# Reordering the fill work and two VectorE steps in the head-pair loop of a fused two-block kernel on one Trainium2 core

## The chip, the cores and the metric

The kernel runs on one core of one Trainium2 chip, everything in fp32. The metric is the device time of one execution in microseconds, lower is better. Before the change the median of three runs is 2681.64 us (2676.53 to 2688.52). The profiled execution is the one of 2681.64 us; its span from the first to the last instruction is 2679.8 us.

## The reference, cut to what matters

The reference is a stack of two model blocks over 256 latent tokens and 256 context tokens. The change lies in the first mixer only, an RWKV-7 layer over 32 heads of width 64, run forwards and backwards:

```python
def rwkv7_mixer(hx, hc, p, v_first_x, v_first_c, ctx_out):
    rx, kx, vx, gx, kkx, wlx, alx, v_first_x = rwkv7_prepare(hx, grid_shift(hx), p, v_first_x)
    ...
    for z in range(2):
        dx, kdx, ax = rwkv7_direction(kx, wlx, alx, p, z)
        yc_z, s_ctx = rwkv7_scan(rc, dc, kdc, vc, kkc, ac, s0, z == 1)
        yx_z, _ = rwkv7_scan(rx, dx, kdx, vx, kkx, ax, s_ctx, z == 1)
        yx = yx + yx_z
        bx = bx + jnp.sum(rx * kdx * r_k, axis=-1, keepdims=True) * vx

def step(s, inp):
    r_t, w_t, k_t, v_t, a_t, b_t = inp
    sa = jnp.einsum('bhvk,bhk->bhv', s, a_t)
    s = s * w_t[:, :, None, :] + sa[..., None] * b_t[:, :, None, :] + v_t[..., None] * k_t[:, :, None, :]
    return s, jnp.einsum('bhvk,bhk->bhv', s, r_t)
```

## The kernel before, in words

The 32 heads are worked through as 16 pairs (`KE`), two heads to the 128 partitions, one pair after the other. All five engines run one long hand-written program each (`pairs_pe`, `pairs_act`, `pairs_dve`, `pairs_pool` and the loads on SyncE), tied by semaphores that each count one kind of event. Each engine works its own list strictly in the written order.

For pair `i` the 512 tokens are cut into 8 chunks of 64. Within a chunk the recurrence becomes a triangular system, whose inverse is grown by doubling over five levels. TensorE's own work for the pair is, in order:

- `first_blocks(i, z)` (L697, L703) for each direction z, `full_blocks(i, z)` (L714), and between them `low(i+1, z)` (L544), the decay and rate products of the next pair;
- for levels 1 to 5: `below(l)` (L736), whose result VectorE masks (`mask_level`, L1167), then `grow(i, l)` (L751, L757 at level 5), whose result VectorE adds (`add_level`, L1174 and L1180) and turns (`turn_inverse`, L1189 and L1193) for the next level;
- `seen_values` (L773) at level 5, two solves in `solve` (L792), `transitions` (L807, L813), `own_states` and `own_reads` (L822, L832);
- a chain of seven state steps: `advance` (L841), which VectorE (L1219) and ScalarE (L1024) scale into the next state, and `read_states` (L852) from the fourth step on.

Between these, TensorE does fill work out of the generator `between(i)`: the transposes of this pair's keys (L605) and reads (L616), and the projections of the next pair, `m = i + 1`: eight key pieces of 512 columns (L553), the output transposes of the pair before (`turn_out`, L624), the bonus sums (`bonus_weights`, L633), sixteen value pieces (L572), the norm of the keys (`norm`, L561, after the seventh value piece), eight read pieces and eight gate pieces (L585, L594). `fill(part, columns)` takes from the generator until so many columns are done. Each piece reports its size as it is done, so the order of the pieces is fixed and only the places at which they are cut move. The sizes are the constants `FILL_...`, one per place. What is left of the generator after the state chain is done then.

Two waits inside the fill matter here. The first value piece of pair m waits for `affine` of pair i-1, two VectorE steps (L1242, L1244) on the output transposes. `norm(m)` waits for `sq_out`, the squared keys of GpSimd:

```python
    def norm(m):
        pe.wait_ge(s["k_out"], m + 1)
        pe.wait_ge(s["sq_out"], m + 1)
```

GpSimd's list for pair i is: `add_eye` twice, `gate`, `decay_before(m)` (L1355, waits for VectorE's first scan), `place_values`, `normalise(i-1)`, `decay_after(m)` (L1359, waits for `dif`, that is for VectorE's `difference(m)`, L1108), `gated(i-1)` (L1425, waits for `affine`), `squares(m)` (L1367 and L1369, gives `sq_out`), and then the directed keys.

VectorE's list for pair i is: `centre(i-1)`, `start_inverse` (L1149) and `mask_context` (L1155) for each direction, `mask_tokens` (L1162) for each direction, then the five levels, with `variance` and `scan(m, 0)` in the first, `scan(m, 1)` and `difference(m)` in the second, `affine(i-1)` and the copy of the bonus sums (L1250) in the third; after them `floor(m)` (L1112), the packing of the next pair's operands, and the state steps.

Of the kernel before, what the change touches and what calls it, by code (L numbers as in the profile page):

```python
# [142 lines left out]
def oth(p):  # L143
    return 64 - 64 * p
# [275 lines left out]
LAST = 5  # L420
FILL_MASKS = 1000
FILL_BELOW = (0, 1000, 1000, 1000, 1100, 500)
FILL_GROWN = (0, 1200, 800, 800, 800, 800)
FILL_SEEN = 500
FILL_SOLVED = 500
FILL_MOVES = 500
FILL_STATES = 512

# [96 lines left out]
def pairs_pe(pe, R, W, S, s, Z):  # L525
# [110 lines left out]
    def second_bank(i):  # L636
        if i + 1 < KE:
            pe.wait_ge(rate[1], i + 2)
        else:
            pe.wait_ge(s["g_out"], KE)  # L640

    def between(i):
        m = i + 1
        ahead = m < KE
        keys = key_pieces(m) if ahead else iter(())
        key = lambda: 512 if next(keys, None if not ahead else 1) is None else 0
        for z in range(2):
            for half in range(2):
                turn_keys(i, z, half)
                yield 290  # L650
            yield key()
        yield key()
        turn_reads(i)
        yield 640
        for _ in range(3):
            yield key()
        if i:
            second_bank(i)
            turn_out(i - 1)
            yield 290  # L660
        for _ in keys:
            yield 512
        bonus_weights(i)
        yield 250
        if not ahead:
            return
        if not i:
            second_bank(i)
        for n, _ in enumerate(value_pieces(m)):
            yield 290  # L670
            if n == 6:
                norm(m)
                yield 512
        for _ in read_pieces(m):
            yield 256

    def fill(part, columns):
        for done in part:
            columns -= done
            if columns <= 0:  # L680
                return

    def first_blocks(i, z):
        bank = 6 if z else 2
        pe.wait_ge(packed[z], 4 * (i + 1))
        if i:
            if z:
                pe.wait_ge(m_out[1], i)
                pe.wait_ge(q_out[1], i)
            else:  # L690
                pe.wait_ge(h_out[0], 7 * i)
                pe.wait_ge(h_out[1], 7 * i)
        for j in range(4):
            for p in range(2):
                a, ch = oth(p), chunk_of(j, p)
                for h in range(2):
                    pe.matmul(ps[a:a + 64, bank + h, 256 + 64 * j:320 + 64 * j], W.ar[rows(h), z, ch, a:a + 64],  # L697
                              W.bk[rows(h), z, ch, a:a + 64], start=True, stop=True)
        for cc in range(4):
            a = oth(cc % 2)  # L700
            for g in range(2):
                for h in range(2):
                    mm = pe.matmul(ps[rows(g), bank + h, 64 * cc:64 * cc + 64], W.bk[rows(h), z, 4 + cc, rows(g)],  # L703
                                   W.ar[rows(h), z, 4 + cc, a:a + 64], start=True, stop=True)
        mm.then_inc(Z("nc_done")[z], 1)
# [69 lines left out]
                        if (j, h, p) == (3, 1, 1):  # L775
                            mm.then_inc(Z("x0_done")[z], 1)

    def solve(i, part):
        for z in range(2):
            pe.wait_ge(u_out[z], 6 * (i + 1))  # L780
        for n, right, done in ((0, W.AT, Z("wa_done")), (1, W.X0, Z("wu_done"))):
            if n:
                fill(part, FILL_SOLVED)
                for z in range(2):
                    pe.wait_ge(x0_out[z], i + 1)
            for j in range(4):
                for h in range(2):
                    for p in range(2):
                        a = oth(p)
                        for z in range(2):  # L790
                            g, q = solved_in(z, p), 4 * h + j
                            mm = pe.matmul(ps[a:a + 64, 2 + 2 * z + n, q * 64:q * 64 + 64], W.U[g:g + 64, z, q, :], right[g:g + 64, z, q, :],  # L792
                                           start=True, stop=True)
                            if (j, h, p) == (3, 1, 1):
                                mm.then_inc(done[z], 1)
# [75 lines left out]
    for i in range(KE):  # L871
        part = between(i)
        first_blocks(i, 0)
        if i + 1 < KE:
            low(i + 1, 0)
        first_blocks(i, 1)
        full_blocks(i, 0)
        if i + 1 < KE:
            low(i + 1, 1)
        full_blocks(i, 1)  # L880
        fill(part, FILL_MASKS)
        for z in range(2):
            pe.wait_ge(eye_out[z], i + 1)
            pe.wait_ge(cm_out[z], i + 1)
            pe.wait_ge(xm_out[z], 2 * (i + 1))
        for l in range(1, LAST + 1):
            if l > 1:
                for z in range(2):
                    pe.wait_ge(t_out[z], (LAST - 1) * i + l - 1)
            below(l)  # L890
            if l == LAST:
                fill(part, FILL_SEEN)
                seen_values(i)
            fill(part, FILL_BELOW[l])
            grow(i, l)
            fill(part, FILL_GROWN[l])
        solve(i, part)
        fill(part, FILL_SOLVED)
        transitions(i, 0)
        fill(part, FILL_MOVES)  # L900
        own_states(i, 0)
        transitions(i, 1)
        fill(part, FILL_MOVES)
        own_states(i, 1)
        for z in range(2):
            own_reads(i, z)
        fill(part, FILL_MOVES)
        for n in range(1, NCH):
            for z in range(2):
                if n < NCH - 1:  # L910
                    advance(i, z, n)
                if n >= 4:
                    mm = read_states(i, z, n)
            if n < NCH - 1:
                fill(part, FILL_STATES)
        mm.then_inc(s["ysum_done"], 1)
        for _ in part:
            pass
# [171 lines left out]
def pairs_dve(dve, R, W, s, Z):  # L1090
# [53 lines left out]
    def start_inverse(i, z):  # L1144
        b = 6 if z else 2
        dve.wait_ge(Z("nc_done")[z], i + 1)
        src = ps[:, b:b + 2, 256:512].rearrange("p b (j n) -> p b j n", n=64)
        mask = W.mask0[:, z, :].unsqueeze(1).unsqueeze(1).broadcast_to([P, 2, 4, 64])
        dve.tensor_tensor(W.T[:, z].rearrange("p (h j) n -> p h j n", h=2), src, mask, ALU.mult).then_inc(Z("t0m")[z], 1)  # L1149

    def mask_context(i, z):
        b = 6 if z else 2
        src = ps[:, b:b + 2, 0:256].rearrange("p b (j n) -> p b j n", n=64)
        mask = W.masks[:, z, 0, 64:128].unsqueeze(1).unsqueeze(1).broadcast_to([P, 2, 4, 64])
        dve.tensor_tensor(W.Ac[:, z], src, mask, ALU.mult).then_inc(Z("cm_out")[z], 1)  # L1155
# [116 lines left out]
    for i in range(KE):  # L1272
        m = i + 1
        ahead = m < KE
        if i:
            centre(i - 1)
        for z in range(2):
            start_inverse(i, z)
            mask_context(i, z)
        mask_tokens(i, 0)  # L1280
        mask_tokens(i, 1)
        for l in range(1, LAST + 1):
            turn_inverse(i, l)
            for z in range(2):
                mask_level(i, z, l)
            if l == 1:
                if i:
                    variance(i - 1)
                if ahead:
                    scan(m, 0)  # L1290
            if l == 2 and ahead:
                scan(m, 1)
                difference(m)
            if l == 3:
                if i:
                    affine(i - 1)
                bonus_weights(i)
            for z in range(2):
                add_level(i, z, l)
        if ahead:  # L1300
            floor(m)
            pack_keys(m, 0)
        if ahead:
            unit_keys(m)
        for z in range(2):
            weights(i, z)
        moves(i, 0)
        queries(i, 0)
        if ahead:
            pack_keys(m, 1)  # L1310
        moves(i, 1)
        state(i, 0)
        queries(i, 1)
        for n in range(1, 7):
            state(i, n)
            if ahead:
                if n == 1:
                    pack_rates(m, 0)
                if n == 2:
                    pack_units(m, 0)  # L1320
                if n == 3:
                    pack_rates(m, 1)
                if n == 4:
                    pack_reads(m, 0)
                if n == 5:
                    pack_units(m, 1)
        if ahead:
            pack_reads(m, 1)
# [1802 lines left out]
```

## Time and profile before

| | |
|---|---|
| median of 3 runs | 2681.64 us |
| profiled execution, time and span | 2681.64 us, 2679.8 us |
| TensorE matmul busy | 2547.5 us, 95% |
| VectorE busy | 1149.5 us, 43% |
| ScalarE, GpSimd busy | 653.5 us, 398.1 us |
| mean granted TensorE clock | 0.989 of full |

The profile's page gives for each engine the time in which it ran an instruction, and a chain of waits that ended last. A row of the time line gives the start and the length of a run of equal instructions in microseconds; where runs of one engine overlap, the pipelined tail of the first is counted in its length, so the start of the next row tells better when the issue of the first was over. Square brackets give the idle time before a row and who ended it. One matmul in fp32 leaves two records.

### The profile page before, as it was taken

What the parts mean: (1) busy time and instruction counts of PE and PEld (TensorE: products, weight loads), DVE (VectorE), ACT (ScalarE), POOL (GpSimd) and SP (SyncE); (2) the same over time, 40 slices, a digit from 0 to 9 for tenths busy, and PEclk for the clock granted to TensorE, in tenths of its full rate; (3) what the DMA queues carried; (4) which work ended last, traced back from release to release, by engine and by line L of the source; (5) the groups of instructions that cost most, each with busy time, mean ns of one, the idle gap of its engine ahead of it and who ended that gap; (6) DMA issues with size and microseconds to landing.
All of it is one profiled execution on the core that took longest, in us unless ns stands there. A gap on an engine that the chain in (4) does not pass through costs nothing.

```text
span 2679.8 us, 66305 instructions
## 1 busy us (share of the span) xinstructions
PE 2547.5 (95%) x29622; PEld 1765.1 (66%) x29622; DVE 1149.5 (43%) x2334; ACT 653.5 (24%) x1355; POOL 398.1 (15%) x439
## 2 busy tenths in 40 slices
PE   5999999999999997999999999999999999999998
PEld 1667777777777776658888764445544468775787
DVE  3766666666666665334463241104611113322512
ACT  3333333333333332121221220003400013101301
POOL 2433333333334331000001000000000001000000
PEclk8999999999999997999999999999999999999999
DMA  6211111111111102724445732220133353331352
GB/s 236 90 37 37 43 39 43 45 37 37 37 45 38 37 27 82 261 94 150 133 134 202 246 110 79 71 71 28 59 125 118 118 168 122 127 126 59 91 153 91
DMA packets 82065, 257.55 MB, mean 96 GB/s; under 512 B 11607, under 2 KB 19384, under 8 KB 81080
## 3 DMA queue, kind: packets, MB, share of 16 engines
q1 hardware_dynamic: 75176, 241.89, 27.7%
q10 hardware_dynamic: 6000, 8.28, 0.9%
q8 instruction: 236, 3.87, 0.6%
q0 software_dynamic: 608, 3.15, 0.3%
q14 instruction: 45, 0.37, 0.0%
HBM read 252.23 MB, written 1.05 MB: 95 GB/s over the span
## 4 chain that ended last, share of the span: by engine, by line
PE 57%; DVE 1%; ACT 1%; DMA 0%; issue 0%; SPq 0%; DVEq 0%; ACTq 0%
PE ps L1853 13%; PE ps L2022 9%; PE ps L1797 8%; PE ps L1733 7%; PE ps L2039 5%; PE ps L1887 4%; PE ps L1927 1%; PE ps L1678 1%; PE ps L1967 1%; PE ps L1947 1%; PE ps L1912 1%; PE ps L1754 1%; PE ps L1742 1%; PE ps L1907 1%; PE ps L1774 1%; PE ps L1830 1%
## 5 line engine op out<-in xcount | busy, mean ns | idle before, releaser
L1853 PE MATMUL ps<-h,ring 128*128 128x256 f32 (+1 forms) x1184 | 363.5, 465 | 0.0
L1853 PEld LDWEIGHTS ps<-h,ring 128*128 128x128 f32 x1184 | 225.0, 190 | 126.2 <-issue 107.1
L2022 PE MATMUL ps<-h,ring 128*128 128x512 f32 (+1 forms) x768 | 256.1, 486 | 0.0
L1797 PE MATMUL ps<-h,ring 128*128 128x256 f32 x1024 | 225.2, 379 | 0.8 <-ACT general L2185 0.8
L1797 PEld LDWEIGHTS ps<-h,ring 128*128 128x128 f32 x1024 | 193.9, 190 | 34.5 <-issue 7.7
L2022 PEld LDWEIGHTS ps<-h,ring 128*128 128x128 f32 x768 | 145.2, 190 | 103.0 <-issue 93.2
L572 PE MATMUL ps<-ring,general 128*128 128x128 f32 x1024 | 141.9, 285 | 11.4 <-DVE x L1244 11.4
L553 PE MATMUL ps<-general,ring 128*128 128x512 f32 x256 | 133.4, 617 | 0.8 <-issue 0.8
L572 PEld LDWEIGHTS ps<-ring,general 128*128 128x128 f32 x1024 | 122.3, 191 | 17.6 <-issue 13.5
L2039 PE MATMUL ps<-general,ring 128*128 128x512 f32 (+1 forms) x384 | 131.0, 486 | 0.0
L2933 POOL TENSOR_TENSOR h<-h,rstd 128x256 f32<-128x256 f32 x15 | 13.0, 882 | 762.1 <-ACT rstd L2156 762.1
L1733 PE MATMUL ps<-general,ring 128*128 128x256 f32 x512 | 114.2, 381 | 1.5 <-PEq L77 1.5
L1193 DVE STREAM_TRANSPOSE general<-general 64x512 f32<-64x512 f32 x160 | 113.0, 706 | 3.6
L736 PEld LDWEIGHTS ps<-general 64*64 64x64 f32 (+1 forms) x5120 | 80.2, 132 | 48.5 <-issue 42.8
L1733 PEld LDWEIGHTS ps<-general,ring 128*128 128x128 f32 x512 | 96.4, 190 | 23.6 <-issue 10.1
L1887 PE MATMUL ps<-ring,h 128*128 128x512 f32 x256 | 110.2, 592 | 0.0
L2039 PEld LDWEIGHTS ps<-general,ring 128*128 128x128 f32 x384 | 73.0, 190 | 50.9 <-issue 45.9
L2340 ACT ACTIVATE general<-ps 128x512 f32<-128x512 f32 (+1 forms) x48 | 23.2, 491 | 331.0 <-PE ps L2022 330.9
L2811 DVE TENSOR_TENSOR general<-ps,general 128x512 f32<-128x512 f32 (+1 forms) x32 | 17.9, 558 | 199.7 <-PE ps L2039 199.7
L2442 DVE COPY h<-ps 128x256 f32<-128x256 f32 x40 | 17.0, 424 | 191.1 <-PE ps L1733 191.1
L736 PE MATMUL ps<-general 64*64 64x32 f32 (+1 forms) x5120 | 89.8, 218 | 9.5 <-issue 7.6
L751 PEld LDWEIGHTS ps<-general 64*64 64x64 f32 x4096 | 67.6, 137 | 42.0 <-issue 36.7
(355 smaller groups left out, 4080.8 us busy)
## 6 DMA issues: line engine op xcount, KB each, us to landing
ring<-in_w_mods SPq DMA_DIRECT2D x96, 512.0 KB, 5.4
ring<-in_w_feature SPq DMA_DIRECT2D x74, 512.0 KB, 3.4
ring<-in_w_rkvg SPq DMA_DIRECT2D x64, 512.0 KB, 3.7
ring<-in_w_in SPq DMA_DIRECT2D x48, 512.0 KB, 3.5
ring<-in_w_merge SPq DMA_DIRECT2D x48, 512.0 KB, 3.5
ring<-in_w_out SPq DMA_DIRECT2D x32, 512.0 KB, 5.3
ring<-in_w_token SPq DMA_DIRECT2D x24, 512.0 KB, 3.9
ring<-in_w_merge SPq DMA_DIRECT2D x48, 256.0 KB, 3.0
```

What stands on the lines that cost most here:

```text
L553: mm = pe.matmul(ps[:, 0, :], W.wt[:, 0, k, :], W.mix_k[:, k, :], start=(k == 0), stop=(k == KD - 1))
L572: mm = pe.matmul(ps[:, 1, j * P:(j + 1) * P], W.mix_v[:, k, j * P:(j + 1) * P], W.wt[:, 1, k, :], start=(k == 0), stop=(k == KD - 1))
L736: mm = pe.matmul(ps[own, b0 + h, j * P:j * P + 32], left, right, start=True, stop=True)
L751: mm = pe.matmul(ps[a:a + 64, b0 + h, j * P:j * P + 32], W.U[g:g + 64, z, q, :], W.Y[g:g + 64, z, q, :], start=True, stop=True)
L1193: last = dve.transpose(W.U[g:g + 64, 1], W.T[a:a + 64, 1])
L1678: mm = pe.matmul(R.ps[32 * q:32 * q + 4, mod_bank(n), :], R.cond[:, k, :], S.slot(("mod", n, step, q))[:, a:a + 512], start=(k == 0), stop ...
L1733: mm = pe.matmul(ps[:, n % 3, 0:NX], weights(key, k % 8), rhs(k), start=(k == 0), stop=(k == K - 1))
L1797: mm = pe.matmul(ps[:, n % 4, 0:NX], weights(key, k), R.h[:, k, 0:NX], start=(k == 0), stop=(k == KD - 1))
L1853: mm = pe.matmul(ps[:, j % 4, 0:width], weights(("feature", l, j), k), R.h[:, k, cols], start=(k == 0), stop=(k == KD - 1))
L1887: mm = pe.matmul(ps[:, (GAP + n) % 4, :], R.h[:, k, t * P:(t + 1) * P], weights(("token", l, g, k // 2), k % 2, 512), start=(k == 0), stop ...
L2022: mm = pe.matmul(ps[:, 2 * b, 0:NQ], weights(key, k), R.h[:, k, 0:NQ], start=(k == 0), stop=(k == KD - 1))
L2039: mm = pe.matmul(ps[:, 2 * b + 1, 0:NQ], weights(key, k), W.F[:, 4 * (RG, MG, DG)[b] + k, 0:NQ], start=(k == 0), stop=(k == KB - 1))
```

## The change

TensorE's fill work is cut at other places, the read transposes (`turn_reads`) come one key piece earlier, `low(i+1, 0)` comes after both `first_blocks`, there is no fill ahead of `seen_values` and none between the two solves, and VectorE gets `start_inverse` for both directions before `mask_context`, and `difference(m)` in level 4 in the place of level 2.

```diff
-FILL_GROWN = (0, 1200, 800, 800, 800, 800)
-FILL_SEEN = 500
-FILL_SOLVED = 500
+FILL_GROWN = (0, 1100, 800, 1000, 800, 800)
+FILL_SOLVED = 800
...
             yield key()
-        yield key()
         turn_reads(i)
         yield 640
-        for _ in range(3):
+        for _ in range(4):
             yield key()
...
-    def solve(i, part):
+    def solve(i):
...
             if n:
-                fill(part, FILL_SOLVED)
                 for z in range(2):
                     pe.wait_ge(x0_out[z], i + 1)
...
         first_blocks(i, 0)
+        first_blocks(i, 1)
         if i + 1 < KE:
             low(i + 1, 0)
-        first_blocks(i, 1)
         full_blocks(i, 0)
...
             if l == LAST:
-                fill(part, FILL_SEEN)
                 seen_values(i)
...
-        for z in range(2):
-            start_inverse(i, z)
-            mask_context(i, z)
+        start_inverse(i, 0)
+        start_inverse(i, 1)
+        mask_context(i, 0)
+        mask_context(i, 1)
...
             if l == 2 and ahead:
                 scan(m, 1)
-                difference(m)
...
+            if l == 4 and ahead:
+                difference(m)
             for z in range(2):
                 add_level(i, z, l)
```

With the constants unchanged otherwise (`FILL_MASKS` 1000, `FILL_BELOW` 1000, 1000, 1000, 1100, 500, `FILL_MOVES` 500, `FILL_STATES` 512), the fill of a pair in the middle of the loop is cut as follows. K, V, R are a key, a value and a read or gate piece, TR the read transposes, TO the output transposes, BW the bonus sums:

| place | before | after |
|---|---|---|
| after grow 1 | K2 TR K3 | TR K2 |
| after below 2, grow 2 | K4 K5, TO K6 | K3 K4, K5 TO |
| after below 3, grow 3 | K7 BW V0, V1-V3 | K6 K7, BW V0-V2 |
| after below 4 | V4-V6 norm | V3-V6 |
| after grow 4 | V7-V9 | norm V7 |
| after below 5, seen values, grow 5 | V10 V11, V12 V13, V14 V15 R0 | none, V8 V9, V10-V12 |
| after solve 1, solve 2 | R1 R2, R3 R4 | none, V13-V15 |
| three places of transitions and reads | R5 to R10 | R0 to R5 |
| after state step 1, 2, 3, 4, 5 | R11 R12, R13 R14, R15, none, none | R6 R7, R8 R9, R10 R11, R12 R13, R14 R15 |

## Rows read from the trace of the kernel before

**Rows 1.** Chain of waits of TensorE, whole span: total us, times, longest us.
```profile
PE ps L714 <- DVE general L1162: 11.6, 16, 1.8
PE ps L572 <- DVE x L1244: 11.4, 14, 0.8
PE ps L585 <- DVE h L1112: 9.5, 15, 1.6
```

**Rows 2.** Time line of one pair from its start at 471.44 us.
```profile
471.44 0.69 PE L697 MATMUL ps<-general 64*64 64x64 f32 x32
...
472.76 1.13 PE L544 MATMUL ps<-general 64*128 64x512 f32 x4
...
473.82 0.69 PE L697 MATMUL ps<-general 64*64 64x64 f32 x32
473.99 0.69 ACT L938 ACTIVATE h<-ps,general 128x512 f32<-128x512 f32 x1 [0.82 <-issue]
...
474.58 0.68 ACT L939 ACTIVATE sq<-ps,general 128x512 f32<-128x512 f32 x1
474.91 1.16 PE L714 MATMUL ps<-general 64*128 64x128 f32 x16
...
475.91 1.03 PE L544 MATMUL ps<-general 64*128 64x512 f32 x4
...
477.60 1.16 PE L714 MATMUL ps<-general 64*128 64x128 f32 x16 [0.67 <-DVE general L1162]
```

**Rows 3.** Time line of the same pair: from `difference` to `squares`.
```profile
490.91 0.69 DVE L1108 TENSOR_TENSOR h<-sq 128x512 f32<-128x512 f32 x1
491.68 1.28 POOL L1359 TENSOR_TENSOR sq<-h 128x512 f32<-128x512 f32 x1 [2.59 <-DVE h L1108]
...
496.57 0.73 POOL L1425 TENSOR_TENSOR ring<-x,sq 128x256 f32<-128x256 f32 x1 [3.62 <-DVE x L1244]
...
497.28 1.56 POOL L1367 TENSOR_SCALAR h<-h,general 128x512 f32<-128x512 f32 x1
...
498.93 1.04 POOL L1369 TENSOR_TENSOR h<-h 128x512 f32<-128x512 f32 x1
```

**Rows 4.** Time line of the same pair, levels 3 and 4.
```profile
495.32 0.50 PE L633 MATMUL ps<-head_ones,general 128*128 128x2 f32 x4
...
498.44 0.75 DVE L1174 TENSOR_TENSOR general<-general,ps 128x256 f32<-128x256 f32 x2 [1.87 <-PE ps L751]
...
499.84 1.43 DVE L1193 STREAM_TRANSPOSE general<-general 64x512 f32<-64x512 f32 x2
499.85 1.14 PE L736 MATMUL ps<-general 64*64 64x32 f32 x64
...
500.92 1.60 PE L572 MATMUL ps<-ring,general 128*128 128x128 f32 x12
501.30 0.76 DVE L1167 TENSOR_TENSOR general<-ps,x 128x256 f32<-128x256 f32 x2
...
502.36 1.02 PE L561 MATMUL ps<-h,head_ones 128*128 128x512 f32 x2
```

**Rows 5.** Time line, the same pair's last state steps and the next start.
```profile
528.48 0.70 PE L594 MATMUL ps<-general,ring 128*128 128x256 f32 x2
...
529.92 0.33 PE L841 MATMUL ps<-general 64*64 64x64 f32 x4 [0.20 <-DVE general L1219]
...
532.18 0.69 PE L697 MATMUL ps<-general 64*64 64x64 f32 x32
```

**Rows 6.** Time line, two long waits of TensorE.
```profile
1025.31 1.16 PE L714 MATMUL ps<-general 64*128 64x128 f32 x16 [1.79 <-DVE general L1162]
...
1181.64 8.27 PE L1783 MATMUL ps<-general 128*128 128x512 f32 x14 [2.00 <-ACT general L2185]
```

**Rows 7.** Windows around these waits: busy us per engine, granted clock, DMA.
```profile
1021.00:1031.70 10.70, 7.45 (x252) 6.62 (x243) 8.58 (x17) 4.85 (x8) 4.83 (x5) 1.00 0.93 269
...
1181.90:1185.20 3.30, 3.30 (x4) 0.90 (x4) 3.22 (x6) 2.15 (x5) 1.93 (x3) 0.50 0.00 0
```

More of the change, by code:

```diff
@@ L896, in pairs_pe @@
             fill(part, FILL_GROWN[l])
-        solve(i, part)
+        solve(i)
         fill(part, FILL_SOLVED)
```

## The prediction

> **What bounds the kernel now.** I read the page's busy shares first: TensorE 95%, nobody else over half. A reader should take from this that the loop is TensorE's work plus its waits, and that moving fill can win no more than the waits are worth. So the next view is the chain of waits for TensorE [rows 1]. Three lines recur once a pair: full_blocks(i, 1) waits for VectorE's token mask (11.6 us in 16), the first value piece waits for affine (11.4 us in 14), the first read piece waits for floor (9.5 us in 15). Last I read the time line of one undisturbed pair, from 471.44 to 532.18 us, 60.7 us long [rows 2 to 5]. All work of a pair is issued in both orders, and none of it changes in size; the sum is therefore waits taken away against waits added, times 15 pairs with a next pair (14 where the pair before is needed).
>
> **Waits that go.**
>
> *Affine.* Before, V0 follows BW, right behind below 3, while affine runs behind mask_level 3. After, grow 3 (1.06 us) lies ahead of BW and V0, and grow 3 itself waits for that same mask; affine and its two steps end about 0.9 us behind the mask, so V0 finds it done. Gain 11.4 us [rows 1].
>
> *Floor.* Before, R0 follows the value pieces right behind grow 5. After, V10 to V12, both solves, V13 to V15 and transitions lie between (over 5 us, from rows of these kinds), and floor needs 1.5 us. Gain 9.5 us [rows 1].
>
> *State chain.* After the last fill piece (528.48 us, 0.53 of issue) TensorE is left with 3.7 - 0.53 = 3.2 us until the next pair at 532.18 [rows 5], for four steps whose matmuls issue in about 0.45 us each when dense; the step itself takes 0.8 us, as it goes through VectorE or ScalarE and back. After, five more pieces (2.65 us) lie behind steps 3, 4 and 5, so two of the three 0.37 us holes and the small one behind step 3 are covered: 0.85 us a pair, 12.7 us.
>
> *Front of the pair.* Before: from the end of first_blocks(i, 1) at 474.91 to full_blocks(i, 1) at 477.60 VectorE does four operations of 0.67 us [rows 2]. After, first_blocks(i, 1) ends 2.2 us into the pair, and only two of these four still lie behind full_blocks(i, 0). But low(i+1, 0) now ends 3.25 us in, and its two sigmoids end 1.4 us behind its issue (473.82 to 474.58 + 0.68) [rows 2]; low(i+1, 1) waits for them where it did not before. It starts at 4.7 us, ends at 5.8, and full_blocks(i, 1) follows at once. Before it started at 6.16 us in this pair, and some 5.93 where first_blocks is issued without a break. The wait for L1162 turns into one of about 0.5 us for ScalarE, and the gain is 0.15 us a pair, 2.3 us.
>
> Together 11.4 + 9.5 + 12.7 + 2.3 = 35.9 us. `turn_reads` a piece earlier costs nothing: its reads are of keys that ScalarE has copied over a microsecond before. `low` behind first_blocks(i, 1) finds its operands, and the packed reads for first_blocks(i, 1) are done before the pair starts.
>
> **The wait that comes.** `difference(m)` is behind mask_level 4 now. What is late next is a queue: GpSimd's decay_after waits for it, and behind decay_after stand gated, then squares, whose sq_out norm waits for on TensorE; everything behind norm in TensorE's list stands too. Before, decay_after ran at 491.68 and GpSimd then idled 3.62 us for affine; squares ended at 499.97 and norm was issued at 502.36, 2.4 us later [rows 3, 4]. After, affine has been done for long and the whole chain runs behind `difference`. By rows 3: from the start of `difference` to that of decay_after 0.77 us, decay_after 1.27, gated 0.71, squares 1.65 + 1.04: 5.44 us. Ahead of it stand 0.12 us from the end of below 4 and 0.67 us until `difference` can follow the masks [rows 4], so sq_out comes 6.2 us after below 4 at the earliest. TensorE has until then four value pieces (twelve records, three pieces, take 1.44 from 500.92 to 502.36, so 2.1) and grow 4 (1.07, as below 4): 3.15 us [rows 4]. That is a wait of at least 3.1 us.
>
> VectorE adds to it. The copy of the bonus sums stands ahead of add_level 3, and BW is now behind grow 3: add_level 3 starts some 0.75 us after grow 3 (0.25 for BW's issue, 0.25 for its last result, 0.15 for the copy), and from the start of an add_level to the end of the transposes are 2.83 us (498.44 to 499.84 + 1.43) [rows 4], 3.6 us in all. Below 4 ends 0.25 + 1.6 + 1.07 = 2.9 to 3.05 us after grow 3. So mask_level 4 is held by 0.5 us, and the wait is 3.6. I take 3.5. In the first pair norm stands between below 4 and grow 4 and there is no gated: 5.44 - 0.71 + 0.79 against the 1.07 us of two value pieces is 4.4 us. Sum: 14 x 3.5 + 4.4 = 53.4 us, with bounds of 14 x 3.1 + 4.4 = 47.8 and 55.
>
> Nothing later gives it back. VectorE's level 5 turning (2.83 us) would fit under TensorE's norm, V7, below 5, seen values and V8, V9 anyway, and GpSimd's directed keys and sum end about 7 us after sq_out, ahead of the unit keys that it needs next (over 8 us).
>
> **The clock.** A wait of this length is one that this kernel has at few places, so its side effect is read there. The wait of 2.00 us ahead of 1181.64 us is followed by a stretch of 3.3 us in which the granted clock is 0.50, that is 1.2 in place of 2.4 GHz; the wait of 1.79 us ahead of 1025.31 lies in a stretch whose clock stays at 1.00 [rows 6, 7]. So a wait of 3.5 us in a pair most likely brings a stretch at the lower level behind it. At half rate over 3.3 us no more than 1.7 us is lost, and nothing if it doesn't fall; part of the stretch will lie in the wait itself and part of the work is small matmuls. I take 1.2 us a pair: 18 us, bounds 0 and 25. The Trainium skill, page "TensorE: Matmul & The Clock Gate", section "HAM oscillation — how this bites in real kernels", tells of a kernel in which a wait in every tile makes every tile start at the low clock, and counsels against such gaps; it speaks against this change as the row does, but its rule is for gaps about as long as this one or longer, and by a strict reading of it the sum would be without the 18 us.
>
> **Sum.** Against the profiled execution, whose time of 2681.6 us is also the median: 2681.6 - 35.9 + 53.4 + 18 = 2717 us, 1.3% slower. The last pair has no next one and its VectorE chain keeps its length: 0.
>
> **Rivals.**
>
> *The clock holds.* The norm wait comes, the lower level doesn't: 2681.6 - 35.9 + 53.4 = 2699 us, by the bounds 2693 to 2701. For it: no pair of before shows what a wait of this length does when it comes back every 61 us. Against it: the row with 2.00 us. The rule of the Trainium skill's page above, read strictly, would make this the case.
>
> *The wait falls out, faster.* If sq_out comes in time for norm, only the gains stand: 2681.6 - 36 = 2646 us. For it: TensorE and GpSimd are tied at just this point, and if VectorE ran its level ahead of TensorE by 3.5 us the wait would vanish. Against it: mask_level 4 can't run before below 4 has ended, and 6.2 us against 3.15 is then arithmetic of rows. It decides where the wait is under about 2.4 us a pair with the clock held, or under 1.2 with a fall each pair.
>
> *It cancels.* The wait is 2 to 2.8 us, since GpSimd's steps run quicker with VectorE idle beside them than they did before [rows 3], and the clock holds in most pairs: 2675 to 2692 us.
>
> *More than the sum.* The slow stretch also slows matmuls ahead of VectorE's chain, and grow 5 or the second solve start to wait; another 1 us a pair gives 2732 us.
>
> **Chances.** The forecast 0.48, its own range 2706 to 2728. Clock holds 0.18. Faster 0.10. Cancels 0.12. More 0.12. The range that leaves out no more than 2 in 10 reaches from 2688 (into the cancelling case) to 2738. A measurement of this kernel tells from no change about 0.5%, 13 us: of the clock-holds case most, 0.13, is slower than that, the rest within. Slower: 0.48 + 0.13 + 0.12 = 0.73. Same: 0.12 + 0.05 = 0.17, of which 0.01 goes to a gain of over 13 us: 0.16. Faster: 0.11.
>
> **What the new profile would show.** In the chain of waits a line for L561 with POOL L1369 as releaser, 15 times, near 50 us in total: this alone proves the main step, and a line of a few microseconds would sink it. The lines of L572 for L1244 and of L585 for L1112 gone. L714's line for L1162 smaller, and in its place one of L544 for ScalarE's rate (L939 before), 5 to 8 us. In the time line two gate pieces behind each of steps 4 and 5. VectorE's `difference` some 10 us later in the pair. The granted clock below the 0.989 of before, with stretches of 0.50 once a pair; a clock as before would put the second case in place of the first. I would be wrong if norm found sq_out ready, or if a wait of this length left the clock alone.

## The result and the profile after

The changed kernel takes 2747.44 us (median of four runs, 2740.39 to 2752.70), the kernel before 2680.81 us: the ratio is 1.0244, 95% interval 1.0207 to 1.0281. It is slower, as forecast, but by 66.6 us where 35 were forecast, and outside the range of 2706 to 2728 us; the wider one, to 2738, does not reach it either. Its profiled execution has a span of 2741.9 us, 62.1 more than before. The page reads:

```profile
span 2741.9 us, 66305 instructions
...
PE 2561.3 (93%) x29622; PEld 1786.5 (65%) x29622; DVE 1150.2 (42%) x2334; ACT 655.3 (24%) x1355; POOL 396.9 (14%) x439
```

The number of instructions is that of before, and of the busy times only TensorE's has grown by more than 2 us (2547.5 before). The chain of waits of TensorE, against [rows 1]:

```profile
PE ps L560 <- POOL h L1367: 55.0, 15, 4.5
...
PE ps L701 <- issue: 9.7, 4, 3.0
PE ps L789 <- issue: 8.4, 9, 1.6
PE ps L543 <- ACT sq L935: 7.8, 12, 1.0
...
PE ps L695 <- issue: 4.4, 3, 2.8
...
PE ps L615 <- issue: 3.5, 3, 1.6
...
PE ps L712 <- DVE general L1158: 2.6, 3, 2.1
```

The first line is norm waiting for squares, 15 times and 55.0 us, and the lines for affine and floor are gone. The wait of full_blocks has shrunk to 2.6 us, with one of low for ScalarE in its place. What was not forecast are the waits for issue: nothing that an engine or a semaphore does ends them.

The norm wait in the time line of one pair, the counterpart of [rows 3, 4]:

```profile
521.97 1.13 PE L734 MATMUL ps<-general 64*64 64x32 f32 x64
...
523.56 0.76 DVE L1163 TENSOR_TENSOR general<-ps,x 128x256 f32<-128x256 f32 x2
524.23 0.68 DVE L1104 TENSOR_TENSOR h<-sq 128x512 f32<-128x512 f32 x1
524.99 1.27 POOL L1357 TENSOR_TENSOR sq<-h 128x512 f32<-128x512 f32 x1 [12.88 <-DVE h L1104]
...
526.23 0.72 POOL L1423 TENSOR_TENSOR ring<-x,sq 128x256 f32<-128x256 f32 x1
...
526.94 1.56 POOL L1365 TENSOR_SCALAR h<-h,general 128x512 f32<-128x512 f32 x1
...
528.58 1.04 POOL L1367 TENSOR_TENSOR h<-h 128x512 f32<-128x512 f32 x1
...
529.76 2.04 PE L560 MATMUL ps<-h,head_ones 128*128 128x512 f32 x2 [3.61 <-POOL h L1367]
```

From the start of `difference` to the end of squares are 5.4 us, GpSimd without a gap. norm itself, 0.95 us of issue before, takes 1.84: the clock has fallen. Windows on the same place (busy us per engine, granted clock, DMA share, GB/s):

```profile
524.90:528.30 3.40, 1.25 (x66) 1.02 (x64) 2.08 (x5) 1.67 (x4) 3.31 (x3) 0.95 0.04 6
528.40:531.80 3.40, 2.04 (x3) 1.04 (x4) 0.63 (x1) 0.00 (x0) 3.21 (x6) 0.50 0.00 0
531.90:534.90 3.00, 3.00 (x120) 2.71 (x123) 0.75 (x2) 0.00 (x0) 2.75 (x4) 0.52 0.00 0
```

So the clock goes down inside the wait, which ends at 529.76 us, and stays down for five microseconds of work behind it. Over the loop, from the first pair's start to the last one's, a window each for the kernel before and then the changed one:

```profile
102.30:1020.30 918.00, 871.34 (x21986) 661.80 (x21986) 581.03 (x1166) 317.60 (x643) 312.20 (x328) 1.00 0.13 38
```
```profile
101.80:1085.10 983.30, 884.55 (x21989) 682.28 (x21988) 581.54 (x1166) 319.41 (x643) 311.00 (x328) 0.95 0.12 35
```

The loop is 65.3 us longer, all of the loss. The trace has 89 us at 1.2 GHz in it, against none before: the clock falls behind each of the 15 norm waits (72 us in all) and behind four waits for issue of 1.9 to 3.0 us (17 us). It has 33 us of waits for issue against 8.5.

### The profile page after: what moved, and what is told of

Its sections match the earlier page's. It is cut to its first block, busy times and chain, and to the rows that moved or that the text cites. A ratio compares the mean times of both kernels' runs of the same rounds, so it can differ in the third digit from the quotient of the medians.

```text
span 2741.9 us, 66305 instructions
## 1 busy us (share of the span) xinstructions
PE 2561.3 (93%) x29622; PEld 1786.5 (65%) x29622; DVE 1150.2 (42%) x2334; ACT 655.3 (24%) x1355; POOL 396.9 (14%) x439
## 4 chain that ended last, share of the span: by engine, by line
PE 55%; DVE 1%; ACT 1%; DMA 0%; issue 0%; SPq 0%; DVEq 0%; ACTq 0%
PE ps L1851 13%; PE ps L2020 9%; PE ps L1795 8%; PE ps L1731 6%; PE ps L2037 5%; PE ps L1885 4%; PE ps L1925 1%; PE ps L1676 1%; PE ps L1965 1%; PE ps L1945 1%; PE ps L1910 1%; PE ps L1752 1%; PE ps L1740 1%; PE ps L1905 1%; PE ps L1772 1%; PE ps L1828 1%
## 5 line engine op out<-in xcount | busy, mean ns | idle before, releaser
L571 PEld LDWEIGHTS ps<-ring,general 128*128 128x128 f32 x1024 | 130.2, 200 | 19.4 <-issue 16.0
L749 PEld LDWEIGHTS ps<-general 64*64 64x64 f32 x4096 | 68.4, 139 | 40.3 <-issue 36.3
```

The lines of the kernel that those rows point to most:

```text
L571: mm = pe.matmul(ps[:, 1, j * P:(j + 1) * P], W.mix_v[:, k, j * P:(j + 1) * P], W.wt[:, 1, k, :], start=(k == 0), stop=(k == KD - 1))
L749: mm = pe.matmul(ps[a:a + 64, b0 + h, j * P:j * P + 32], W.U[g:g + 64, z, q, :], W.Y[g:g + 64, z, q, :], start=True, stop=True)
```

## The experiments

All ratios are to the kernel before on the same chip, whose medians lay between 2680.8 and 2685.1 us, with 95% intervals. "Loop" is the window as above.

| run | median us | ratio | loop us | TensorE busy | waits for issue |
|---|---|---|---|---|---|
| before | 2680.8 | | 918.0 | 871.3 | 8.5 |
| change | 2747.4 | 1.0244 (1.0207-1.0281) | 983.3 | 884.6 | 33.0 |
| e1 | 2804.3 | 1.0439 (1.0415-1.0464) | 1037.4 | 920.2 | 6.1 |
| e2 | 2684.5 | 1.0000 (0.9985-1.0015) | 919.9 | 864.7 | 44.9 |
| e3 | 2685.3 | 0.9999 (0.9986-1.0012) | 922.4 | 866.8 | 45.6 |
| e4 | 2669.5 | 0.9941 (0.9920-0.9962) | 909.0 | 855.1 | 41.1 |
| e5 | 2675.6 | 0.9965 (0.9953-0.9978) | 912.2 | 861.5 | 37.7 |
| e6 | 2691.1 | 1.0029 (1.0015-1.0042) | 928.1 | 868.7 | 21.9 |
| e7 | 2718.1 | 1.0136 (1.0117-1.0155) | 960.6 | 885.1 | 27.2 |
| e8 | 2667.5 | 0.9942 (0.9927-0.9957) | 901.9 | 865.5 | 22.8 |
| e9 | 2706.1 | 1.0090 (1.0074-1.0105) | 947.1 | 896.6 | 27.0 |
| e10 | 2679.9 | 0.9985 (0.9971-0.9999) | 912.9 | 866.7 | 8.6 |
| e11 | 2661.6 | 0.9933 (0.9915-0.9951) | 902.9 | 870.7 | 26.9 |
| e12 | 2684.6 | 1.0004 (0.9993-1.0015) | 919.7 | 869.1 | 13.0 |
| e13 | 2684.6 | 1.0002 (0.9990-1.0013) | 918.9 | 873.0 | 7.5 |
| e14 | 2739.0 | 1.0205 (1.0181-1.0228) | 972.9 | 879.5 | 25.6 |
| e15 | 2698.6 | 1.0057 (1.0042-1.0072) | 939.4 | 894.6 | 20.5 |

### The late difference and the queue behind it

**e1**, on the kernel before:

```diff
             if l == 2 and ahead:
                 scan(m, 1)
-                difference(m)
...
+            if l == 4 and ahead:
+                difference(m)
```

> The kernel before with one part of the change alone: difference(m) in level 4. If the wait of norm for squares is the cause of the loss, it must be even longer here, since norm stands behind below 4 without grow 4 between: 6.5 us from the end of below 4 to sq_out against 1.44 us of value pieces, some 5 us a pair, 75 us in all, and about 20 us more where the clock falls behind it, and none of the gains: 2770 to 2785 us. If the loss comes from TensorE's new cuts of the fill, this is no slower than before: 2681 us.

Measured 2804.3 us, 19 more than the upper end. The wait is as computed:

```profile
PE ps L561 <- POOL h L1370: 73.2, 15, 5.2
PE ps L714 <- DVE general L1162: 11.7, 16, 1.8
PE ps L572 <- DVE x L1244: 11.4, 14, 0.8
PE ps L585 <- DVE h L1112: 9.5, 15, 1.6
```

The rest is the clock: TensorE's busy time is 48.9 us longer for the same instructions, where 20 were expected.

**e2**, the changed kernel with `difference(m)` back in level 2 (the edit of e1 the other way round).

> The changed kernel with difference(m) back in level 2. The wait of L560 for squares goes (55 us) and the falls of the clock with it (about 22 us by the balance of the two profiles). If the rest of the balance is right, the four gains of 36 us stand against some 20 us of new waits for nothing but issue: 2665 to 2672 us, slightly faster than before. The rival, that the whole excess over the forecast was the clock, gives 2646 us and issue waits as few as before.

**e3**, the changed kernel, GpSimd's list alone:

```diff
         if ahead:
+            squares(m)
             decay_after(m)
...
         if ahead:
-            squares(m)
             directed_keys(m)
```

> The changed kernel with difference(m) left in level 4, but GpSimd's squares(m) ahead of decay_after(m) and gated(i-1). If the cost of the late difference is only that squares is queued behind it, the wait of norm goes here too and the time is that of the run with difference back in level 2, within 5 us: 2665 to 2675 us. If the late difference costs through VectorE or ScalarE, it stays 20 us or more slower than that run.

e2 gives 2684.5 and e3 2685.3 us, and neither has a wait for squares. With `difference` still in level 4, e3 is back where e2 is: the late difference costs through GpSimd's queue, and by nothing else that these two runs can tell. But they are 12 and 10 us above what was expected, and equal to the kernel before. Everything else in the change, forecast as a gain of 36 us, comes to nothing. The longest lines of e2's waits say why:

```profile
PE ps L695 <- issue: 10.9, 5, 3.6
PE ps L789 <- issue: 8.9, 12, 1.6
PE ps L701 <- issue: 8.4, 4, 2.5
PE ps L755 <- issue: 6.1, 10, 1.0
```

### The waits for issue

The longest one of the changed kernel's L695, in first_blocks:

```profile
754.63 0.55 PE L695 MATMUL ps<-general 64*64 64x64 f32 x20
...
758.00 0.39 PE L695 MATMUL ps<-general 64*64 64x64 f32 x10 [2.82 <-issue]
```

The DMA view of 753.8 to 755.6 us has weights alone, and that of 755.7 to 757.0 us an instruction packet of 16 KB behind them (columns: packets, MB, share of 16 engines):

```profile
q1 hardware_dynamic: 126, 0.48, 69.8%
```
```profile
q8 instruction: 1, 0.02, 4.6%
```

In the loops of all seventeen traces, every wait of TensorE from 0.25 us up with issue as its releaser ends 1.2 to 1.6 us after an instruction packet has landed; the packets themselves come 5 to 6 us apart on average. The loop takes 175 of them, one per 256 instructions of TensorE, and in none of the loops do two start less than 3.2 us apart, while 64 records of the level products with their weight loads, 128 instructions, are issued in 1.07 us. In the changed kernel every third pair (70.0, 71.0, 68.0, 69.9, 69.4 us against 62.1 to 66.1) has a wait for issue of 1.9 us or more in it. That period fits the packets: 175 in 15 pairs are 35 in three, so the end of a packet comes back to the same place in every third pair.

**e4** is e2 with one wait more on SyncE, which holds the load of the gate weights until `full_blocks` of the next pair is done:

```diff
+                    if x == "g" and m >= 2:
+                        sp.wait_ge(s["xa_done1"], m)
```

> The changed kernel with difference back in level 2 and the load of the gate weights held until full_blocks of the next pair is done. In the changed kernel every third pair is 5 to 8 us longer, with a wait for issue of 2.3 to 3 us in first_blocks while the 512 KB of gate weights land and a 16 KB instruction packet lands right behind them. If these two collide, holding the load takes 10 to 15 us off the run without it: 2653 to 2660 us. If the instruction packets are late for another reason (the dense small matmuls without fill between), the time stays within 4 us of it.

2669.5 us, 15 below e2: the load costs as much as expected, though the time is 10 us above the expected range, as e2's was above its own. The longest issue wait goes from 3.6 to 1.9 us, and the stretches at 1.2 GHz that e2 had behind such waits (24 us) are gone. In the loop this shows as 9.5 us less busy time and only 3.8 us less waiting for issue: most waits for issue stay, and so does the period of three pairs (62.0 to 63.0 us against 57.5 to 60.9). What the load does is to make some of them long.

**e5** has the new fill cuts alone, **e6** the new order of first_blocks, low, start_inverse and mask_context alone:

> The kernel before with the new cuts of the fill alone; first_blocks, low, start_inverse, mask_context and difference stand as before. Theory: three of the four gains (affine, floor, state chain, 33 us) come from the cuts, and so do the new waits for issue (dense runs of small matmuls without fill, and the gate weights landing at the start of the next pair), some 30 us with the clock: 2678 to 2690 us, the time of before, with L792 and L757 waiting for issue 6 us and more each. Rival: the waits for issue come from the two first_blocks standing together; then this runs at 2655 to 2665 us.

> The kernel before with first_blocks, low, start_inverse and mask_context in the new order, all else as before. By the forecast 0.15 us a pair is won, less than can be measured: 2677 to 2684 us, with L714's wait for L1162 nearly gone and a wait of L544 for ScalarE of 5 to 10 us in its place. If two first_blocks standing together starve TensorE of instructions: 2690 us and more, with 10 us of issue waits at L697 and L703.

e5 runs at 2675.6 us, just under its bracket, with 37.7 us of waits for issue against 8.5. Of these 11.1 are in the two first_blocks, though low stands between them:

```profile
PE ps L701 <- issue: 6.3, 5, 1.7
PE ps L695 <- issue: 4.8, 4, 1.5
```

e6 is slower, 2691.1 us: 21.9 us of them, 14.3 in the two first_blocks. The forecast had that order as a gain of 2.3 us.

**e12**, e6 with the gate load held as in e4:

> The kernel before with first_blocks, low, start_inverse and mask_context in the new order (2691.1 us) and in addition the load of the gate weights held until full_blocks of the next pair. If that order loses because the gate weights delay the instruction packets just where both first_blocks want them, the loss goes: 2680 to 2685 us. If it loses through the density of the two first_blocks alone, it stays at 2689 to 2693 us.

2684.6 us: 6.5 us come back, and e6's loss with them. **e13** tries the collision without the new order, on the kernel before:

```diff
+                    if x == "g" and m >= 2:
+                        sp.wait_ge(s["ysum_done"], m - 1)
```

> The kernel before with one wait more on SyncE: the load of the gate weights is held until the state chain of the pair is done, so that its 512 KB land during the next pair's first_blocks, in the changed kernel's place. If weights landing there delay the instruction packets, the waits for issue at L697 and L703 rise to 10 us or more and every third pair is 2 to 3 us longer: 2690 to 2700 us. If the issue waits of the changed kernel come only from its cuts of the fill, this stays at 2681 to 2685 us.

Nothing: 2684.6 us, ratio 1.0002, 7.5 us of issue waits. But the load did not come to the changed kernel's place. A window each of e13 from 1.2 us behind the start of a pair (at 655.48) and of the changed kernel from the start of a pair (at 889.65), the last number being GB/s:

```profile
656.70:659.30 2.60, 2.60 (x86) 1.71 (x79) 1.59 (x4) 1.76 (x4) 1.09 (x1) 1.00 0.69 208
```
```profile
889.60:891.90 2.30, 2.30 (x134) 2.23 (x136) 1.70 (x5) 1.75 (x3) 0.24 (x1) 1.00 0.73 228
```

On average over the pairs the gate weights land from 1.2 to 3.9 us behind the start in e13, from 0.1 us ahead of it to 2.3 behind in the changed kernel and in e5, and from 1.9 ahead to 0.7 behind in the kernel before and, within 0.1 us, in e6. So e13 shows only that a load at the later place does no harm in the order of before. That the load needs the new order of first_blocks to cost anything is not shown, and e5's 11.1 us with low between them speak against it.

**e10**, on the kernel before, joins the solves:

```diff
             if n:
-                fill(part, FILL_SOLVED)
...
-        fill(part, FILL_SOLVED)
+        fill(part, 2 * FILL_SOLVED)
         transitions(i, 0)
```

> The kernel before with one edit: no fill between the two solves, and 1000 columns behind them in the place of 500, so that 128 small matmuls (256 instructions) are issued in 2.2 us without a break. If dense runs outrun the fetching of instructions, L792 waits for issue 8 to 10 us in the profile (1.9 before) and the time rises by 5 to 9 us: 2686 to 2692 us. If the issue waits of the changed kernel come from elsewhere, this is 2681 to 2685 us.

The first case did not come: in the loop no wait for issue stands at the solves, and the time is 2679.9 us. One dense run alone costs nothing here.

**e8**, e4 with a value piece ahead of seen values and one between the solves (`FILL_SEEN` 250, 250 between the solves, `FILL_GROWN[5]` 500, `FILL_SOLVED` 500), and with low between the first_blocks and VectorE's `start_inverse` and `mask_context` in the order of before:

> The run with the gate load held and difference back in level 2 (2669.5 us), and in addition a value piece between seen values and below 5 and one between the two solves, taken from the places behind them, and low between the two first_blocks as before. If dense runs of small matmuls use up instructions faster than they are fetched, the waits for issue (48 us in that run's profile, 9.0 at L791, 11.3 in first_blocks) fall by 15 us or more: 2648 to 2658 us. If density has nothing to do with it, the waits only move and the time stays within 4 us of 2669.

The waits for issue fall from 41.1 to 22.8 us, as the theory has it, but the median is only 2 us lower and the loop 7. The waits for issue are 18.3 us less, TensorE's busy time is 10.4 us more (865.5 against 855.1) for the same matmuls with no stretch at 1.2 GHz in either, and full_blocks' wait for VectorE, back at 9.9 us in the loop, stands in the place of low's 9.2. Why the busy time rose stays open. **e11** puts a transpose into that wait (`fill(part, 1)` ahead of `full_blocks(i, 1)`, `FILL_MASKS` 800):

> The best run so far (small runs split, gate load held, difference in level 2; 2667.5 us) with the first key transpose moved from behind full_blocks(i, 1) to ahead of it, where TensorE waits 0.67 us for VectorE's masks. At 0.47 us of work a pair this takes up to 6 us off: 2661 to 2665 us. If the masks are then late for below 1, the wait moves there and the time stays at 2667.

2661.6 us, 0.9933 (0.9915 to 0.9951): the lowest median, 0.7% under the kernel before. The intervals of e4, e8 and e11 overlap, though, and e11's loop is 1 us longer than e8's, so these three can't be told apart.

### The price of the clock

**e7** has norm after the ninth value piece (`n == 8` in place of `n == 6`), the change otherwise whole.

> The changed kernel with norm behind the ninth value piece in place of the seventh. The wait for squares must shrink by two value pieces of 0.53 us in 14 pairs or more, from 55 to about 39 us. That is still 2.6 us a pair, longer than the 2.00 us behind which the clock fell in the kernel before: if such waits still bring the falls, only the wait's 16 us come back: 2726 to 2734 us. If most falls go with it, some 15 us more come back: 2710 to 2718 us.

The wait shrank to 37.7 us, 2.5 us a pair. Yet the clock fell behind it in 14 of the 15 pairs, and the profile still has 82 us at 1.2 GHz. Its span is 17 us shorter, as if only the wait had moved; the median, 2718.1 us, is 29 us lower, at the upper end of the second case. As a price of the clock the run is inconclusive.

**e9**, the changed kernel:

```diff
         pe.wait_ge(s["k_out"], m + 1)
+        if m:
+            for k in range(3):
+                pe.matmul(ps[:, 0, :], R.head_ones[:, :], W.mix_k[:, k, :], start=True, stop=True)
         pe.wait_ge(s["sq_out"], m + 1)
```

> The changed kernel with three matmuls of 512 columns more ahead of norm's wait for squares, 0.95 us each; their sums are overwritten by norm and the output is the same. They add work only where TensorE would stand still for 3.7 us. If the falls of the clock behind that wait cost time of their own, they stop: about 0.7 us of wait is left a pair, the stretches at 1.2 GHz inside the loop shrink from 88 us to under 30 (those behind issue waits stay), and the time falls by 12 to 22 us to 2725 to 2735 us. If the falls cost nothing, since they lie in the wait itself and over small matmuls, it stays at 2747 us.

2706.1 us: 41 us less time for 45 matmuls more, twice what was expected. What is left of the wait:

```profile
PE ps L563 <- POOL h L1370: 12.3, 15, 1.8
```

10 us at 1.2 GHz are left of 89. **e14** and **e15** are the change and e9, each with the gate load held as in e4:

> The changed kernel, difference in level 4 and the norm wait in place, with the gate load held until full_blocks of the next pair. If the collision costs the same here as with difference in level 2 (15 us), 2728 to 2736 us, with the longest issue waits under 2 us.

> The run with three filler matmuls in the norm wait (2706 us) with the gate load held. All falls of the clock inside the loop should be gone, so that its distance to the changed kernel with the gate load held is the price of the falls behind the norm wait alone: 2690 to 2697 us, 35 to 42 us below that run. If it is less than 25 us below, part of what the filler won was not the clock.

2739.0 against 2698.6 us, 40 us apart as between the change and e9, with 75 us at the low level in the one and 3.4 in the other. The gate load is worth 7 to 9 us here, not 15. By the busy times the price is smaller: e15's 894.6 less 43 for the fillers (45 of 0.95 us) is 852, against e14's 879.5, 28 us. The two loops are 33.5 us apart, with 5.1 of them in waits for issue; the rest up to 40 lies outside the loop, where no filler is. The measures leave 28 to 40 us.

## Why the prediction missed

Its main step held. The forecast of the norm wait was 53.4 us, it is 55.0; it arose by the queue that was named (e3), and the waits for affine and floor went away as described. The state chain did too: from its first `advance` to the next pair are 6.80 us on average before, with five fill pieces, and 8.68 after, with ten of 0.53 us, so 0.77 us a pair are won where 0.85 were forecast. That the clock falls behind the wait held as well, in each of the 15 pairs. The size is off by 31 us, by two terms of the sum. The loop's own balance shows them, before against change:

| term | forecast | measured |
|---|---|---|
| waits that go | -35.9 | -42: other engines' waits 36.3 to 10.2 us, and 16.2 us less busy at full clock (871.3 to e4's 855.1) |
| norm's wait | +53.4 | +55.0 |
| clock | +18 | +29 by busy time (884.6 against e4's 855.1) |
| waits for issue | 0 | +24.5 |
| sum | +35.5 | +66, the loop +65.3 |

The first row counts the lower busy time as waits that went, since holes under the tail of a matmul show as busy time; that all of the 16.2 us are such holes is not shown. e4 and e8, whose matmuls are the same and whose clock never fell, differ by 10.4 us of busy time and by 18.3 us of waits for issue the other way, so the split between this row and that of the waits for issue is not firm; their sum is.

**The term that was not in it.** The sum set waits taken away against waits added and took both from the engines. The chain of waits of before did have lines with "issue" as releaser, and I passed over them since they were small. By their place behind the packets I take them for TensorE out of instructions. The new cuts and the two first_blocks bring more of them (e5: 37.7, e6: 21.9 against 8.5), and the new cuts bring the gate weights' landing fully onto first_blocks. That is why e2, with the norm wait out, is no faster than before: 36.4 us of new waits for issue and 9.5 us of busy time at the low clock (864.7 against e4's 855.1) stand against 42 won. The step that fails most plainly is the front of the pair, with a gain of 0.15 us a pair. From the pair's start to the last matmul of full_blocks are 7.22 us on average before and 7.81 in e6, of which 0.19 and 1.14 are waits for issue. Without these the gain would be there, 7.03 against 6.67; with them e6 loses 10 us of loop.

**The term that was mis-sized.** The clock's price was bounded at 1.7 us a pair, from one stretch of 3.3 us. Behind six of the 15 norm waits there are two such stretches (one of them in the windows above), 72 us in all or 4.8 a pair, so the bound itself was wrong; the runs give 1.9 to 2.7 us a pair. The Trainium skill, page "TensorE: Matmul & The Clock Gate", section "HAM oscillation — how this bites in real kernels", says of its kernel that each tile starts cold behind its wait. This trace agrees, with a fall behind each of the 15 norm waits of 3.5 to 4.5 us, and the filler runs show that it is the idling which costs (e9, e15).

**The rivals.** Clock holds, the case of the strict reading: refuted, as the clock fell in every pair with such a wait, and in e7 still behind waits of 2.5 us. The wait falls out: refuted, and e2 shows that even then there would have been no gain. Cancels: refuted. More than the sum came nearest, at 2732 us, but for another reason than the one named there.

What stays open: why TensorE's busy time rises where its waits for issue go (e8); the clock's price between 28 and 40 us; how much of the waits for issue in first_blocks each of order, density and load makes; and how far ahead TensorE's instructions are fetched, which e10 shows only as far enough for one dense run.

## What to carry to other kernels

When a producer is moved later, follow everything queued behind its consumer on that engine to the next wait of the bounding engine: here one late VectorE step cost 55 us of wait, since `gated` and `squares`, which did not need it, stood behind a GpSimd step that did, and putting `squares` first (e3) took that cost away. Count the time behind a recurring wait at the lower clock as a cost of its own, of the same order as the wait; if the wait can't be removed, work in it should be worth more than its own length, as matmuls whose result is thrown away already won 41 us here (e9). And where small matmuls are issued back to back, the gain of closing a hole is not its length: read the waits for issue, and keep large loads from landing there (15 us in e4).

## What the runs showed of the hardware that I had not expected

TensorE's instructions come in packets of 16 KB, for 256 instructions each, never less than 3.2 us apart in these traces, and a packet behind a load of 512 KB left TensorE without work for up to 3.6 us. Such a wait also brings the clock down: each of the seven stretches at 1.2 GHz in e2 (24 us) comes at a wait for issue of 1.9 to 3.6 us. The clock fell behind waits for squares of 2.5 us as well, in 14 of 15 pairs of e7. And 45 matmuls added to the waits made the kernel 41 us faster (e9).
